# Encoder layer: the norms' sums rounded two groups ahead of their product, their additions on another engine, and other small moves in the order

**Trace summary.** One profiled execution on the slowest core, in us unless ns is written; L12 is line 12 of the kernel. 1 busy time (PEld: TensorE's weight loads), 2 busy tenths in 40 slices (PEclk: granted clock), 3 DMA queues, 4 the chain that ended last, 5 costly groups with the idle time before them and its releaser, 6 DMA issues.

```text
span 3215.7 us, 47464 instructions; the slowest of 8 cores (3196.8 to 3215.7 us)
## 1 busy us (share of the span) xinstructions
PE 2887.0 (90%) x16308; PEld 1293.3 (40%) x16308; DVE 1720.7 (54%) x1852; ACT 894.4 (28%) x902; POOL 741.0 (23%) x735
## 2 busy tenths in 40 slices
PE   4989989899799988999889999889998898999996
PEld 1434434344344444444433444334443433444443
DVE  4564433544365554446756677543675657633433
ACT  2121211321132123542323242344422323121211
POOL 0110224120313034342431231233412122001102
PEclk9999999999999999999999999989999998999998
DMA  9796776364634546557464533565466432643422
GB/s 213 177 211 172 162 169 174 101 150 158 174 109 146 149 136 173 175 164 220 145 187 125 158 122 129 168 180 183 128 217 195 132 127 87 224 145 109 163 85 80
DMA packets 195322, 500.20 MB, mean 156 GB/s; under 512 B 34100, under 2 KB 60468, under 8 KB 193524
## 3 DMA queue, kind: packets, MB, share of 16 engines
q1 hardware_dynamic: 143972, 366.34, 35.1%
q0 software_dynamic: 51120, 130.83, 18.2%
HBM read 415.78 MB, written 143.07 MB: 174 GB/s over the span
## 4 chain that ended last, share of the span: by engine, by line
PE 71%; DVE 8%; DMA 7%; issue 6%; ACT 5%; POOL 1%; SPq 1%; DVEq 0%; ACTq 0%; POOLq 0%
PE ps L875 40%; PE ps L886 21%; PE ps L946 3%; PE ps L981 2%; PE ps L910 2%; DMA kns<-big 2%; ACT big L1066 1%; PE ps L918 1%; DMA big<-x 1%; DMA big<-cats 1%; ACT big L1044 1%; DVE big L1125 1%; DMA vs<-big 1%; ACT big L1036 1%; DVE big L1254 1%
## 5 line engine op out<-in xcount | busy, mean ns | idle before, releaser
L875 PE MATMUL ps<-big 128*128 128x512 bf16 x7240 | 1659.0, 388 | 66.0 <-DVE big L1104 18.8
L875 PEld LDWEIGHTS ps<-big 128*128 128x128 bf16 x7240 | 705.3, 100 | 966.0 <-issue 194.0
L886 PE MATMUL ps<-big 128*128 128x512 bf16 x3168 | 710.0, 384 | 5.2 <-DVE big L1111 2.7
L1094 DVE SCALAR_TENSOR_TENSOR big<-big,ps 128x1024 f32<-128x1024 f32 x198 | 241.3, 1219 | 510.0 <-ACT big L1036 509.7
L886 PEld LDWEIGHTS ps<-big 128*128 128x128 bf16 x3168 | 307.4, 99 | 386.7 <-issue 36.8
L1066 ACT ACTIVATE big<-ps 128x1024 bf16<-128x1024 f32 x288 | 294.2, 1022 | 543.4 <-PE ps L946 543.2
L1036 ACT ACTIVATE big<-ps 128x1024 f32<-128x1024 f32 x198 | 202.8, 1024 | 803.4 <-PE ps L875 754.0
L1235 DVE TENSOR_TENSOR big<-big 128x1024 bf16<-128x1024 bf16 x288 | 270.2, 940 | 207.6 <-ACT big L1066 207.2
L1111 DVE SCALAR_TENSOR_TENSOR big<-ps,big 128x1024 f32<-128x1024 f32 x144 | 176.0, 1223 | 374.6 <-PE ps L886 374.5
L1104 DVE TENSOR_TENSOR big<-big,ps 128x1024 bf16<-128x1024 f32 x198 | 240.0, 1212 | 179.2 <-PE ps L875 149.5
L1254 DVE RECIPROCAL big<-big 128x128 f32<-128x128 f32 x256 | 233.7, 933 | 7.0 <-DVE big L1242 0.5
(11 more groups left out here) (78 smaller groups left out, 1677.1 us busy)
## 6 DMA issues: line engine op xcount, KB each, us to landing
big<-c_gu SPq DMA_DIRECT2D x176, 512.0 KB, 4.1
big<-c_d SPq DMA_DIRECT2D x128, 352.0 KB, 3.9
big<-x SPq DMA_DIRECT2D x40, 512.0 KB, 6.4
big<-x SPq DMA_DIRECT2D x8, 2048.0 KB, 17.2
x1s<-big SPq DMA_DIRECT2D x32, 512.0 KB, 5.9
big<-vs POOLq DMA_DIRECT2D x32, 512.0 KB, 7.2
big<-c_wout SPq DMA_DIRECT2D x32, 512.0 KB, 6.0
big<-x1s SPq DMA_DIRECT2D x8, 2048.0 KB, 12.7
```

What stands on the lines that cost most here:

```text
L875: ins = e.matmul(out=PS(b + t, [[1, TT]]), lhsT=A16(wo + dc * 256, [[1, P]]), rhs=A16(oh + (dc * SUP + t * TT) * 2, [[1, TT]]), start=(dc ...
L886: ins = e.matmul(out=PS(b + t, [[1, TT]]), lhsT=A16(o_w[it["slot"]] + q * 256, [[1, P]]), rhs=A16(o_act + (q * SUP + t * TT) * 2, [[1, TT] ...
L1094: e.scalar_tensor_tensor(out=fl(o_th), in0=fl(o_th), scalar=1.0, in1=PS(b, [[1, SUP]]), op0=ALU.add, op1=ALU.mult).then_inc(v_r, 1)
```

**Starting point.**

| | before |
|---|---|
| median of 3 runs | 3223.66 us (3222.34 to 3227.92) |
| the profiled execution's own time | 3217.43 us |
| its span on the slowest core | 3215.7 us (cores 3196.8 to 3215.7) |
| granted TensorE clock, mean of each core | 0.957 to 0.962 |
| PE busy | 2887.0 us (90%), 16308 matmuls |
| DVE busy | 1720.7 us (54%), 1852 instructions |
| ACT busy | 894.4 us (28%), 902 |
| POOL busy | 741.0 us (23%), 735 |
| the chain that ended last | PE 71%; DVE 8%; DMA 7%; issue 6%; ACT 5% |

**Reference program.**

```
x = x + 0.5 * swiglu(rms_norm(x, norm_ffn1), w_gate1, w_up1, w_down1)   # D_FF 2816
h = rms_norm(x, norm_mix); proj = h @ w_in                              # A: 8 q / 2 kv heads of 64; B: 8 heads of 64
a_out = banded_attention(aq, ak, av, 128, sink=a_sink)                  # rotary on aq, ak, bq, bk
b_out = merge of banded attention at (window, dilation) (128,1), (512,4), (2048,16)
x = x + concat(a_out, b_out) @ w_out
x = x + 0.5 * swiglu(rms_norm(x, norm_ffn2), w_gate2, w_up2, w_down2)
return rms_norm(x, norm_final)

rms_norm(x, g) = x * rsqrt(mean(x * x) + 1e-6) * g
swiglu(h, g, u, d) = (silu(h @ g) * (h @ u)) @ d
```

**Modification.**

- Rounding (HL) becomes an item of its own. It is placed ahead of NS: two dense groups lie between them in the gate and up stretches, one (D2) in the second norms that end in the down groups; at the very end of the kernel nothing lies between. It waits for the Ln of the last norm instead of its Exp.
- The additions (AD) become items too, each one square later than its square, and all are made by VectorE; GpSimd makes none. With an out projection (OP) the squares are placed one OP group behind the group whose result they read.
- The Ln/Exp result has a place of its own for each half super.
- In a step of attention PV comes ahead of S.
- The strided copy of the rotated keys (KN) is in two items in two groups, and their store (RS) is one group later.
- The first U of a second half waits only for GpSimd's rotary work; the stores' waits move to the fifth and ninth U.
- In step 0 the table pieces (T) are spread evenly, and the loads and squares of the norms for step 1 come one or two groups earlier.

```diff
-                        beat(seg, dict(k="OP", j=j + 1, t=t, mm=mm, w=w, free=[w]), dict(k="Q", nz=("in", j + 1, t), i=mm, n=4))
+                        nz = ("in", j + 1, t)
+                        more = [dict(k="AD", nz=nz, i=1)] if mm == 3 else []
+                        if mm:
+                            more.append(dict(k="Q", nz=nz, i=mm - 1))
+                        beat(seg, dict(k="OP", j=j + 1, t=t, mm=mm, w=w, free=[w]), *more)
...
+    def squares(nz, i):
+
+        return ([dict(k="AD", nz=nz, i=i - 1)] if i >= 2 else []) + [dict(k="Q", nz=nz, i=i)]
...
         if j == 0:
             for q in range(2, 22):
                 at(q, pieces.pop(0))
-            at(12, dict(k="XSL", j=1, t=0))
+            at(10, dict(k="XSL", j=1, t=0))
             for i in range(4):
-                at(18 + i, dict(k="Q", nz=("in", 1, 0), i=i, n=4))
+                at(17 + i, *squares(("in", 1, 0), i))
+            at(21, dict(k="AD", nz=("in", 1, 0), i=3), dict(k="HL", nz=("in", 1, 0)))
...
+            nz = ("mix", j - 1, 0) if j <= 5 else ("fin", j - 6, 0)
             for m in range(NDC):
-                at(1 + m, dict(k="Q", nz=("mix", j - 1, 0), i=m, n=8))
...
+                at(1 + m, *squares(nz, m))
...
+            at(9, dict(k="AD", nz=nz, i=7), dict(k="HL", nz=nz))
+            at(11, dict(k="NS", nz=nz))
...
         elif j < 4:
             at(0, dict(k="XSL", j=j + 1, t=0))
             for i in range(4):
-                at(5 + i, dict(k="Q", nz=("in", j + 1, 0), i=i, n=4))
-                at(14 + i, dict(k="H", nz=("in", j + 1, 0), i0=2 * i, i1=2 * i + 2))
-            at(12, dict(k="NS", nz=("in", j + 1, 0)))
-            at(17, dict(k="XSL", j=j + 1, t=1))
-            for i in range(2):
-                at(21, dict(k="Q", nz=("in", j + 1, 1), i=i, n=4))
-            late = {0: [dict(k="Q", nz=("in", j + 1, 1), i=i, n=4) for i in (2, 3)], 2: [dict(k="NS", nz=("in", j + 1, 1))]}
+                at(5 + i, *squares(na, i))
+                at(13 + i, dict(k="H", nz=na, i0=2 * i, i1=2 * i + 2))
+            at(9, dict(k="AD", nz=na, i=3), dict(k="HL", nz=na))
+            at(11, dict(k="NS", nz=na))
+            at(16, dict(k="XSL", j=j + 1, t=1))
+            at(20, *squares(nb, 0))
+            at(21, *squares(nb, 1))
+            late = {0: squares(nb, 2) + squares(nb, 3), 1: [dict(k="AD", nz=nb, i=3), dict(k="HL", nz=nb)], 2: [dict(k="NS", nz=nb)]}
         elif j < 8:
             at(0, dict(k="XSL", j=j + 1, t=0), dict(k="CL", j=j + 1, t=0))
-            at(OP_AT[0] + 5, dict(k="NS", nz=("in", j + 1, 0)))
+            q = OP_AT[0] + 1
+            at(q, dict(k="AD", nz=na, i=2), dict(k="Q", nz=na, i=3))
+            at(q + 1, dict(k="AD", nz=na, i=3), dict(k="HL", nz=na))
+            at(q + 3, dict(k="NS", nz=na))
...
-            late = {3: [dict(k="NS", nz=("in", j + 1, 1))]}
+            late = {0: [dict(k="AD", nz=nb, i=2), dict(k="Q", nz=nb, i=3)], 1: [dict(k="AD", nz=nb, i=3), dict(k="HL", nz=nb)], 2: [dict(k="NS", nz=nb)]}
...
-        if self.n_s < end:
-            u, st = self.steps[self.n_s]
-            out.append(dict(k="S", n=self.n_s, u=u, st=st))
...
-        if self.n_pv < self.n_s - LAG or (self.n_s == end and self.n_pv < end and not out):
+        if self.n_pv < self.n_s + (self.n_s < end) - LAG or (self.n_s == end and self.n_pv < end):
...
+        if self.n_s < end:
+            u, st = self.steps[self.n_s]
+            out.append(dict(k="S", n=self.n_s, u=u, st=st))
...
-                        held.append((q + 1, dict(k="KN", y=it)))
-                    held.append((q + 2, dict(k="RS", y=it)))
+                        held.append((q + 1, dict(k="KN", y=it, q=0)))
+                        held.append((q + 2, dict(k="KN", y=it, q=1)))
+                    held.append((q + (3 if it.get("what") == "KB" else 2), dict(k="RS", y=it)))
...
+                    if "hs_w" in it:
+                        e.wait_ge(q_r, it["hs_w"])
                     if "out_w" in it:
                         for q in range(2):
                             e.wait_ge(s_out[q], it["out_w"][q])
+                    if "vst_w" in it:
                         for q in range(3):
                             e.wait_ge(s_vst[q], it["vst_w"][q])
...
-                elif k == "NS":
+                elif k == "AD":
+                    e.wait_ge(a_sq, it["sq"] + 1)
+                    if it["ac"]:
+                        e.wait_ge(v_ac, it["ac"])
+                    if it["i"] == 1 and it["hl_w"]:
+                        e.wait_ge(v_hl, it["hl_w"])
+                    prev = o_sq[(it["sq"] - 1) % 2] if it["i"] == 1 else o_acc
+                    e.tensor_tensor(out=fl(o_acc), in0=fl(prev), in1=fl(o_sq[it["sq"] % 2]), op=ALU.add).then_inc(v_ac, 1)
+                elif k == "HL":
                     n = 2 * it["nzi"]
-                    e.wait_ge(q_ac, it["ac_w"])
+                    e.wait_ge(v_ac, it["ac_w"])
                     if it["nzi"]:
-                        e.wait_ge(a_rs, it["nzi"])
+                        e.wait_ge(a_r, it["hl_ar"])
                     e.tensor_copy(A16(o_hl[0], [[1, SUP]]), fl(o_acc)).then_inc(v_hl, 1)
                     e.wait_ge(v_hl, n + 1)
                     e.tensor_tensor(out=A16(o_hl[1], [[1, SUP]]), in0=fl(o_acc), in1=A16(o_hl[0], [[1, SUP]]), op=ALU.subtract).then_inc(v_hl, 1)
```

More of the change, by code:

```diff
@@ L133, in dense_beats @@
     casts = [dict(k="C", i=i) for i in range(42)]
[L134 to L137, removed]
+    def squares(nz, i):
+        return ([dict(k="AD", nz=nz, i=i - 1)] if i >= 2 else []) + [dict(k="Q", nz=nz, i=i)]
+    a, b = ("in", 0, 0), ("in", 0, 1)
+    beat((0, 0), *squares(a, 0), *squares(a, 1), *squares(a, 2), *squares(a, 3), dict(k="AD", nz=a, i=3), dict(k="HL", nz=a),
+         *squares(b, 0), *squares(b, 1), *squares(b, 2), *squares(b, 3), dict(k="NS", nz=a),
+         dict(k="AD", nz=b, i=3), dict(k="HL", nz=b), dict(k="H", nz=a, i0=0, i1=8))
+    beat((0, 0), dict(k="NS", nz=b), dict(k="H", nz=b, i0=0, i1=8))
     for j in range(9):
@@ L147, in dense_beats @@
                 at(q, pieces.pop(0))
-            at(12, dict(k="XSL", j=1, t=0))
+            at(10, dict(k="XSL", j=1, t=0))
             for i in range(4):
-                at(18 + i, dict(k="Q", nz=("in", 1, 0), i=i, n=4))
-        elif j <= 5:
+                at(17 + i, *squares(("in", 1, 0), i))
+            at(21, dict(k="AD", nz=("in", 1, 0), i=3), dict(k="HL", nz=("in", 1, 0)))
+        else:
+            nz = ("mix", j - 1, 0) if j <= 5 else ("fin", j - 6, 0)
             for m in range(NDC):
-                at(1 + m, dict(k="Q", nz=("mix", j - 1, 0), i=m, n=8))
[L154 to L164, removed]
+                at(1 + m, *squares(nz, m))
+                if j <= 5:
+                    at(13 + m, dict(k="H", nz=nz, i0=m, i1=m + 1))
+                    at(14 + m, dict(k="XL", j=j, m=m))
+                else:
+                    at(13 + m, dict(k="F", j=j - 6, m=m))
+                    at(14 + m, dict(k="OS", j=j - 6, m=m))
+            at(9, dict(k="AD", nz=nz, i=7), dict(k="HL", nz=nz))
+            at(11, dict(k="NS", nz=nz))
+            if j > 5:
+                for m in range(5):
+                    at(17 + m, dict(k="XL", j=j, m=m))
         gate_up(seg, j, 0, ex)
@@ L169, in dense_beats @@
             if j == 0:
-                its += [pieces.pop(0)]
-                if m == 2:
+                its += [pieces.pop(0), pieces.pop(0)]
+                if m == 1:
                     its.append(dict(k="NS", nz=("in", 1, 0)))
@@ L185, in dense_beats @@
             for q in range(22):
-                for _ in range(2):
-                    if pieces:
-                        at(q, pieces.pop(0))
+                at(q, pieces.pop(0))
         late = {}
+        na, nb = ("in", j + 1, 0), ("in", j + 1, 1)
         if j == 0:
@@ L192, in dense_beats @@
             for i in range(4):
-                at(6 + i, dict(k="Q", nz=("in", 1, 1), i=i, n=4))
-                at(15 + i, dict(k="H", nz=("in", 1, 1), i0=2 * i, i1=2 * i + 2))
-            at(13, dict(k="NS", nz=("in", 1, 1)))
+                at(6 + i, *squares(nb, i))
+                at(14 + i, dict(k="H", nz=nb, i0=2 * i, i1=2 * i + 2))
+            at(10, dict(k="AD", nz=nb, i=3), dict(k="HL", nz=nb))
+            at(12, dict(k="NS", nz=nb))
         elif j < 4:
@@ L219, in dense_beats @@
             its = [dict(k="D", j=j, half=1, m=m, w=w, free=[w])] + late.get(m, [])
+            if j == 0 and pieces:
+                its.append(pieces.pop(0))
             if j == 8:
-                its.append(dict(k="Q", nz=("fin", 3, 0), i=m, n=8))
+                its += squares(("fin", 3, 0), m)
             if j < 4:
@@ L228, in dense_beats @@
                 own[3 + n * (len(own) - 4) // 14].append(casts.pop(0))
-    beat((9, 0), dict(k="NS", nz=("fin", 3, 0)), *[dict(k="F", j=3, m=m) for m in range(NDC)],
```

(49 more changed lines are left out.)

48 lines of the change are left out of this document (10 added, 38 removed).

**Outcome.** The kernel now needs 4.7% less time.

| | before | changed |
|---|---|---|
| profiled execution's own time | 3217.43 us | 3071.25 us |
| span on the slowest core | 3215.7 us | 3069.4 us |
| granted TensorE clock, by core | 0.957 to 0.962 | 0.975 to 0.981 |
| ratio of the times | | 0.9532, 95% interval 0.9515 to 0.9549 |

The change made the kernel 4.7% faster. The changed kernel's plain median of four runs is 3105.85 us, but two of the four were disturbed on one die; the ratio leaves those out and is what counts: 0.9532 of about 3225 us is 3075 us. A second set of runs gave 0.9544 (0.9525 to 0.9563).

The account below looks back on a forecast made before the run. TensorE was taken to bound the kernel, busy 2887 us of a 3216 us span, its idle and slow time to be won. Sum: 3224 - 100 - 50 - 12 + 8 - 5 + 14 = 3079 us, range 3040 to 3125 us.

Parts of the forecast that it names:

- its largest pair of terms: TensorE's waits for the rounding ahead of the norms' product: 100 us won, plus 50 us from the clock around them.
- 100 us of idle time: Rounding two groups earlier (one in second norms) removes nearly all of about 120 us in 26 waits; 20 us kept.
- 50 us of clock behind it: Clock falling to 0.50 around each rounding wait loses some 2.5 us, 26 times, 65 us; 50 us of it counted.
- 14 us for collisions in the attention stretches: VectorE's 111 additions collide with masks and evictions there; charged as 14 us lost.
- its way to a slower kernel: VectorE, waiting for squares, delays evictions over 1.5 us at each of 111 additions: about 3250 us; chance of slower 0.03.
- the 136 us of work predicted: VectorE takes 111 additions at about 1.225 us each: 136 us more work, off the path while it has slack.
- 8 us for a later store: Later store of the keys may lengthen TensorE's 16.7 us of waits behind the values' copies by 8 us.
- Counted at 5 us: PV ahead of S in attention may take 5 us from the waits of the scores, 49.2 us.
- Counted at 12 us: Waits of the first U after a projection fall by perhaps 12 us of 18.8.

**Why the prediction was right in its sum, and where its terms were off.**

The forecast was 3079 us with a range of 3040 to 3125 us; measured was about 3075 us by the ratio of 0.9532, 4.7% faster. The direction and the main cause were right. That the sum came out within 4 us was luck: its largest pair of terms was too big, and parts that it had small or not at all made up for it.

**The main cause is the early rounding.** Before, VectorE began the two instructions that split a norm's sum only when it had read out the group just ahead, and TensorE stood still for them: 144.5 us in 27 waits, one of them 24.8 us at the start of the kernel. One such norm before the change, start and length in us of the CAST (L1123), the subtraction (L1125) and the product (L918), ahead of which TensorE had stood still for 3.48 us:

```profile
2930.22 0.69 DVE big L1123
2931.01 1.24 DVE big L1125
2932.38 1.86 PE ps L918 x4
```

The same norm, the 25th of 27, in the changed kernel; the rounding is done just as the matmuls ahead of the product end, and the product has no wait:

```profile
2783.84 0.69 DVE L1165 CAST big<-big 128x1024 bf16<-128x1024 f32 x1 [0.17 <-DVE big L1159]
2784.64 1.23 DVE L1167 TENSOR_TENSOR big<-big 128x1024 bf16<-128x1024 f32 x1
2786.01 1.02 PE L948 MATMUL ps<-big 128*128 128x512 bf16 x4
```

In the changed kernel the wait is 39.5 us in 5. With only the rounding put back the kernel lost about 101 us and the wait was 127 us; with the early rounding and step 0's small moves kept and five other parts undone, it was 120 us faster than before, of 150 us in all. The prediction took 100 us from this wait, and the wait itself shrank by 105 us.

**What the rounding was worth in time.** The prediction counted 150 us for it: 100 us of idle time and 50 us of clock behind it. The runs give 101 to 120 us. The wait went, but the time did not follow it in full: with the rounding put back alone, core 5 waited 88 to 90 us more for it, stood idle only 67 to 80 us more in all, and was busy 35 to 39 us longer. A part of the time that this wait took, other waits take in its absence. Taking the whole wait as time won is the step that was off, by 20 to 33 us, and the clock by 11 to 15 us.

**The clock.** The prediction read that after such a wait the granted clock stood at 0.50 for some 5 us and that 2 us then held 6 matmuls instead of 11, and it counted 50 us for 26 of them. TensorE's busy time on core 5, for the same 16308 matmuls, fell from 2887.0 to 2820.2 us, 66.8 us, and the mean clock rose from 0.957 to 0.976. With only the rounding put back it stood at 0.962. So the effect is there, but the 66.8 us are those of the whole change. The waits for the rounding account for 35 to 39 us of them, less than the 50 us counted; the other 28 to 32 us belong to the rest of the change, for which the sum had no clock term, and which of its waits gave them was not separated. The Trainium skill, page "TensorE: Matmul & The Clock Gate", section "What's actually happening", gives 1.2 GHz to an idle and 2.4 GHz to a busy array; the two levels of the granted clock in these traces, 0.50 after the pause and 1.00 in steady work, agree with it.

**The additions on VectorE.** The prediction charged 14 us for collisions in the attention stretches, and its way to a slower kernel was that 111 additions hold up readouts. The total shows neither: with the additions put back on GpSimd the ratio was 0.9549 against 0.9544. But this zero is a sum of two effects. With the additions on VectorE the first halves of steps 1 and 2, which hold no attention, were 9.6 and 7.8 us longer in the mean of the six cores whose trace holds all matmuls, with 2.3 to 24.2 us a core of new waits for weight loads; and the attention stretches, where the charge was placed, were shorter, by 7.5 us in the second half of step 3, 5.5 us in the first of step 5, and 4.9 and 9.2 us in those of step 6. VectorE did not gain the 136 us of work predicted either, but 57.8 us (1720.7 to 1778.5), mostly because its 288 mask multiplications went from 940 to 718 ns each, 63.5 us less, once GpSimd had no additions. That shorter masks shorten these stretches is likely, not shown: two other stretches with masks stayed as they were.

**The keys' store.** The prediction added 8 us for a later store behind which ScalarE waits. The sign was right and the size a third: TensorE's wait behind the values' copies grew from 16.7 to 27.1 us, and with the copies and stores put back where they were the kernel was 0.7 points, about 24 us, faster than the changed one. A good half of that is TensorE's shorter wait, 14.7 us; the other part was not traced. It is the one part of the change that was put back alone and without which the kernel was faster.

**The order of scores and values.** Counted at 5 us; with the scores first again the kernel was about 13 us slower (ratio 0.9584 against 0.9544, intervals that just overlap) and the wait for the Exp rose from 34.3 to 51.6 us. The 5 us held neither all of this wait nor the clock behind it.

**The waits for the stores.** Counted at 12 us. TensorE's wait fell by 11.2 us (18.8 to 7.6 us) as predicted; with these waits put back the one time that can be compared has a ratio of 0.9575 against 0.9544, about 10 us slower, without an interval.

**Left out of the sum: the squares of the out projections.** Before, ScalarE reached a square before VectorE had read out its source and stood there, with the Exp of the scores behind it: 139.0 us in 30 waits of ScalarE, 19.9 us in 4 in the changed kernel. With the squares put back with their group these waits were 100.2 us in 24, and the kernel was about 18 us slower, 5 to 9 us, in the mean of six cores, in each of the three half steps in which out projections and attention meet. The sum had no term for it; that is a step the prediction missed.

So the terms against what was measured: 30 to 49 us too much for the rounding and its clock, and 16 us too little charged for the keys' store, stand on one side; 18 us missing for the squares, 8 us too little for the order and 14 us too much charged for the additions on the other, with a part that no run placed. The parts put back one at a time cost 101, 18, 13 and about 10 us and gave 24 us back, a net of 118 us against a whole of 150 us; the other 32 us are not placed. Step 0's moves, the places of the norm's result and what the parts do together are among what was never run alone. From the other side, the early rounding with step 0's moves gave 120 us and all the other parts together 30 us.

**What to carry to other kernels.**

In an order shared by all engines, look for two short instructions of a side engine that stand directly ahead of a TensorE instruction and depend on nothing recent, and put one or two groups of matmuls between them: 26 waits of about 4.6 us were worth over 3% here, two thirds as idle time (67 us) and a third as clock (35 us). Price a wait of TensorE with the slow matmuls behind it, read from a stretch of a few us beside it, but do not take the whole wait as time won: of 88 us of wait, 67 us were. A strided copy into a buffer waits for the last store out of it; half of that copy and the store placed one group later cost 24 us here. And where a change of engine moves the total by nothing, compare stage by stage: here 17 us lost in two half steps met 27 us gained in four others.

**What the runs showed of the hardware that I had not expected.**

VectorE's multiplication of two bf16 tiles in SBUF (128x1024) took 940 ns in the mean, up to 4646 ns, while GpSimd made additions of 2370 ns, and 718 ns, at most 1754 ns, when it made none; the medians were 692 and 685 ns. With the additions back on GpSimd the mean was 884 ns and the longest 4240 ns. The Trainium skill, page "GPSIMD Engine Reference", section "Key points", says that GpSimd shares its SBUF interfaces with VectorE and contends with instructions that have two SBUF inputs; these runs agree, with 718 ns in the mean without GpSimd's additions and 884 to 940 ns with them. The same section puts VectorE at about twice GpSimd's speed for elementwise work: an addition of two f32 tiles of 128x1024 took 1218 ns there and 2387 ns on GpSimd, a factor of 1.96. The end of the kernel did not move by it (ratio 0.9549 with the additions on GpSimd, 0.9544 on VectorE), but the stages did: four half steps with attention were 5 to 9 us shorter with the additions on VectorE, and the first halves of steps 1 and 2, where TensorE then waited for weight loads, 8 to 10 us longer.
